# Unequal halves for the 5-block core, other stretches of gather pieces, and a head's queries in parts

**Profiler page.** The page is one execution under the profiler, slowest core; times in us unless marked ns, Lnnn a source line. Parts: engine busy times, 40 slices in busy tenths (PEclk is TensorE's granted clock), DMA queues, the critical chain, the costliest instruction groups (busy, mean ns, idle before and its releaser), DMA issues.

```text
span 623.7 us, 5179 instructions; the slowest of 8 cores (611.6 to 623.7 us)
## 1 busy us (share of the span) xinstructions
PE 445.6 (71%) x1498; PEld 238.5 (38%) x1498; DVE 316.0 (51%) x780; ACT 208.9 (33%) x559; POOL 376.1 (60%) x319
## 2 busy tenths in 40 slices
PE   0799998799978878767765856585647666656565
PEld 0699896565824324224221412141212121212122
DVE  0979267631795866555434444444444333233234
ACT  2534732523244443242224222422232233222224
POOL 1716765000354632877877787777777778777740
PEclk9989999999999989989989997999897979797988
DMA  5974338409999999999899999999999989999994
GB/s 144 288 287 136 105 99 284 154 1 354 339 414 400 339 341 370 332 333 322 264 270 261 282 266 288 263 287 271 283 283 256 285 261 267 268 283 265 292 346 185
DMA packets 39855, 167.87 MB, mean 269 GB/s; under 512 B 5632, under 2 KB 6272, under 8 KB 33664
## 3 DMA queue, kind: packets, MB, share of 16 engines
q0 software_dynamic: 32320, 134.24, 68.1%
q1 hardware_dynamic: 7344, 32.86, 15.6%
q10 hardware_dynamic: 144, 0.26, 0.2%
HBM read 166.81 MB, written 0.52 MB: 268 GB/s over the span
## 4 chain that ended last, share of the span: by engine, by line
POOL 40%; PE 23%; issue 14%; DVE 9%; DMA 8%; ACT 4%; ACTq 1%; DVEq 0%; POOLq 0%
POOL UV L2126 20%; POOL UV L2129 18%; PE PS L611 7%; DMA UV<-uv,IDX 6%; PE PS L1095 3%; PE PS L635 3%; PE PS L623 2%; DVE JUNK L1996 2%; PE PS L694 2%; PE PS L1074 2%; DMA UV<-uv,HALF 2%; PE PS L651 1%; DVE SQ_OF L1511 1%; PE PS L714 1%; DVE XL L1507 1%
## 5 line engine op out<-in xcount | busy, mean ns | idle before, releaser
L1095 PE MATMUL PS<-UV,DIAG 128*128 128x512 f32 x510 | 278.9, 682 | 140.0 <-ACT DIAG L1445 139.4
L1996 DVE SCALAR_TENSOR_TENSOR JUNK<-UV,N 128x1024 f32<-128x1024 f32 x128 | 156.9, 1226 | 222.9 <-DMA UV<-uv,ROW 110.3
L1095 PEld LDWEIGHTS PS<-UV,DIAG 128*128 128x128 f32 x510 | 96.7, 207 | 318.9 <-ACT DIAG L1445 243.7
L2126 POOL DMA_INDIRECT UV<-uv,ROW x116 | 135.9, 1172 | 35.3 <-issue 35.0
L2129 POOL DMA_INDIRECT UV<-uv,HALF x118 | 130.5, 1106 | 42.1 <-issue 35.1
L1437 ACT ACTIVATE GELU<-DOT 128x1 f32<-128x1 f32 x128 | 25.9, 202 | 268.0 <-DVE JUNK L1996 267.9
L2132 POOL DMA_INDIRECT UV<-uv,IDX x38 | 47.7, 1254 | 93.0 <-DVE IDX L1928 53.7
L2051 POOL TENSOR_TENSOR WL<-WRAW,WH 128x512 fp32r<-128x512 f32 x32 | 44.1, 1411 | 45.8 <-ACT WH L1131 45.8
L1445 ACT ACTIVATE DIAG<-consts,COEF 128x128 f32<-128x128 f32 x128 | 51.4, 401 | 4.3
L1440 ACT ACTIVATE COEF<-GELU,GW 128x1 f32<-128x1 f32 x128 | 37.7, 295 | 4.2
L1074 PEld LDWEIGHTS PS<-HWT,WQ_MIXED 128*128 128x128 f32 x224 | 26.0, 192 | 2.4 <-issue 2.4
(11 more groups left out here) (203 smaller groups left out, 502.6 us busy)
## 6 DMA issues: line engine op xcount, KB each, us to landing
WRAW<-w_in SPq DMA_DIRECT2D x18, 512.0 KB, 4.2
WQ_MIXED<-w_q SPq DMA_DIRECT2D x4, 2048.0 KB, 11.4
WO_MIXED<-w_out SPq DMA_DIRECT2D x2, 2048.0 KB, 11.8
WQ_MIXED<-w_in SPq DMA_DIRECT2D x2, 1024.0 KB, 12.3
WDQ_MIXED<-w_in SPq DMA_DIRECT2D x2, 1024.0 KB, 16.3
UV<-uv,HALF POOLq DMA_INDIRECT x118, 6.2
UV<-uv,ROW POOLq DMA_INDIRECT x116, 5.4
WRAW<-w_in SPq DMA_DIRECT2D x4, 256.0 KB, 6.4
```

Of the source, the lines that this page charges most:

```text
L1095: mm = pe.matmul(bank(2 + i), DIAG[n % 4][:, :], UV[n % RING][:, D + i * 512:D + (i + 1) * 512], start=False, stop=n == SLOTS - 1 - i)
L1996: dve.scalar_tensor_tensor(out=JUNK[n % 2][:, :], in0=UV[n % RING][:, 0:D], scalar=1.0, in1=N2[:, :], op0=ALU.mult, op1=ALU.mult, accum_ou ...
L2126: pool.indirect_dma_start(UV[n % RING][:, a * 512:(a + 1) * 512], None, quarter, bass.IndirectOffsetOnAxis(ap=ROW[:, a, n:n + 1], axis=0)) ...
```

**Old kernel.**

| | us |
|---|---|
| median of the timed runs (lowest, highest) | 632.31 (630.52, 632.8) |
| the profiled execution | 625.47 |
| span of its slowest core (4) | 623.7 |

**Computes.**

```python
def peer_ffn(x, w_query, sub_keys, u, v):
    ...
    def one_block(xb):                                   # 128 tokens
        qh = jnp.einsum('td,dhk->thk', xb, wq)           # 8 heads x 256
        s1 = jnp.einsum('thk,hnk->thn', qh[..., :PEER_HALF], sub_keys[:, 0])
        s2 = jnp.einsum('thk,hnk->thn', qh[..., PEER_HALF:], sub_keys[:, 1])
        v1, i1 = lax.top_k(s1, PEER_TOPK)
        v2, i2 = lax.top_k(s2, PEER_TOPK)
        ...                                              # the 16 best of the 256 sums: top_s, idx
        g = jax.nn.softmax(top_s, axis=-1)
        act = jax.nn.gelu(jnp.einsum('thkd,td->thk', u[idx], xb))
        return jnp.einsum('thk,thkd->td', g * act, v[idx])

def reference(x, ...):
    h = x
    for l in range(DEPTH):                               # DEPTH is 1
        n1 = rmsnorm(h, norm_mix_w[l])
        proj = jnp.einsum('bsd,de->bse', n1, w_in[l])    # 7 sections of 512: q, f, i, g of HGRN2, q, k, v of attention
        hg_out = hgrn2_group(...)                        # recurrence over all tokens before
        da_out = diff_attention_group(...)               # attention over all tokens before, masked by chunks of 64
        h = h + jnp.einsum('bse,ed->bsd', jnp.concatenate([hg_out, da_out], -1), w_out[l])
        h = h + peer_ffn(rmsnorm(h, norm_ffn_w[l]), ...)
    return rmsnorm(h, norm_final_w)
```

**Patch.**

- On the core of 5 blocks the first half holds 384 tokens and the second 256, instead of 512 and 128. The places in the buffers stay 512 apart; the widths of the casts, squares, sums and matmuls follow. The attention scores still go in parts of 512 and 128.
- `PACE` on the core of 3 blocks ends at slot 113 instead of 120. On the core of 4 blocks it was 7/3 pieces a slot from slot 19 to 119; it is 15/4 from slot 19 to 28, and one piece from then on.
- On all cores the two halves of a later head's queries and its scores are computed behind slots 7, 9 and 11 of a head, in three parts. Behind slot 7 it was all at once. ScalarE's copy of the queries comes behind slot 10.

```diff
--- before.py
+++ after.py
@@ -44,7 +44,7 @@
 SLOTS = PEER_HEADS * TOPK
 LATE = 2
 
-PACE = {1: (64, 120, 15, 4), 2: (50, 120, 25, 8), 3: (32, 120, 8, 3), 4: (19, 120, 7, 3)}
+PACE = {1: (64, 120, 15, 4), 2: (50, 120, 25, 8), 3: (32, 113, 8, 3), 4: (19, 29, 15, 4)}
 
 
 Q_, F_, I_, G_, DQ_, DK_, DV_ = range(7)
@@ -67,12 +67,18 @@
     return slice(512 * i, 512 * (i + 1))
 
 
+def first_half(tiles):
+
+    return 3 if tiles == 5 else 4
+
+
 class Plan:
 
 
     def __init__(self, tiles):
         self.tiles, self.tokens = tiles, tiles * P
-        self.widths = [512, self.tokens - 512] if tiles > 4 else [self.tokens]
+        self.first = first_half(tiles)
+        self.widths = [self.first * P, self.tokens - self.first * P] if tiles > 4 else [self.tokens]
         self.wide = [max(256, width) for width in self.widths]
         halves = len(self.widths)
         self.short, self.mixed = tiles <= SHORT, tiles in MIXED
@@ -88,7 +94,11 @@
         return (g % HEADS, g // HEADS) if s == F_ else (g // 2, g % 2)
 
     def columns(self, i):
-        return slice(512 * i, 512 * i + self.widths[i])
+        return slice(self.widths[0] * i, self.widths[0] * i + self.widths[i])
+
+    def place(self, t):
+
+        return t // self.first, slice(t % self.first * P, (t % self.first + 1) * P)
 
     def pieces(self, n):
 
@@ -337,8 +347,9 @@
             for h in range(PEER_HEADS):
                 for k in range(TOPK):
                     steps.append(("slot", h * TOPK + k))
-                    if k == TOPK // 2 - 1 and h + 3 < PEER_HEADS:
-                        steps.append(("queries", h + 3))
+                    if h + 3 < PEER_HEADS:
+                        steps += {7: [("query_half", (h + 3, 0))], 9: [("query_half", (h + 3, 1))], 10: [("query_copy", h + 3)],
+                                  11: [("query_scores", h + 3)]}.get(k, [])
                     if (h, k) == (0, TOPK // 2) or (h and k == 2 and h + 1 < PEER_HEADS):
                         steps.append(("weights", h + 1))
             return steps
@@ -552,7 +563,8 @@
                 pe.wait_ge(ssq_done, 1)
                 pe.wait_ge(early_in, 16 * EARLY)
                 for t in range(p.tiles):
-                    mm = pe.matmul(PS[:, 7, 2 * t:2 * t + 2], SSQ[:, t * P:(t + 1) * P], ones[:, 0:2], start=True, stop=True)
+                    i, ts = p.place(t)
+                    mm = pe.matmul(PS[:, 7, 2 * t:2 * t + 2], SSQ[:, half(i)][:, ts], ones[:, 0:2], start=True, stop=True)
                 mm.then_inc(sum_done, 1)
 
             def token_norms(p):
@@ -801,8 +813,8 @@
                             mm = pe.matmul(bank(p.bank(n))[:, 0:p.wide[ts]], w[:, k, h * P:(h + 1) * P], x[:, ts, k, 0:p.wide[ts]],
                                            start=first, stop=last)
                         else:
-                            mm = pe.matmul(bank(p.bank(n)), x[:, g // 4, k, g % 4 * P:(g % 4 + 1) * P], w[:, k, :], start=first,
-                                           stop=last)
+                            i, ts = p.place(g)
+                            mm = pe.matmul(bank(p.bank(n)), x[:, i, k, ts], w[:, k, :], start=first, stop=last)
                     return mm
 
                 def wait_bank(n):
@@ -962,11 +974,11 @@
                     else:
                         pe.wait_ge(at_max, 2 * h)
 
-                    for i, width in enumerate(p.widths):
+                    for i, width in enumerate((512, p.tokens - 512)):
                         for c in range(2):
                             cs = slice(64 * c, 64 * c + 64)
-                            mm = pe.matmul(bank(4 + 2 * c + i)[:, 0:width], DQ[cs, h, :], DK[cs, h, p.columns(i)], start=True, stop=True)
-                            if i == len(p.widths) - 1:
+                            mm = pe.matmul(bank(4 + 2 * c + i)[:, 0:width], DQ[cs, h, :], DK[cs, h, 512 * i:512 * i + width], start=True, stop=True)
+                            if i == 1:
                                 mm.then_inc(at_s, 1)
 
                 def att_turn(h):
@@ -1062,18 +1074,20 @@
                         pe.wait_ge(taken, 1)
                         pe.matmul(key_scores(0, a), QT[0][:, a, :], SUB[0][:, a, :], start=True, stop=True).then_inc(scored, 1)
 
-                def queries(h):
-
-                    if h % 2 == 0:
-                        pe.wait_ge(wq_in[h // 2], 16)
-                    if h >= 2:
-                        pe.wait_ge(q_out, h - 1)
-                    for a in range(2):
-                        ms = slice((h % 2) * 256 + a * P, (h % 2) * 256 + (a + 1) * P)
-                        for k in range(KD):
-                            mm = pe.matmul(tiles(4 + h % 2)[:, a, :], wq[h // 2][:, k, ms], HWT[:, k, :], start=k == 0,
-                                           stop=k == KD - 1)
-                    mm.then_inc(q_done, 1)
+                def query_half(h, a):
+
+                    if a == 0:
+                        if h % 2 == 0:
+                            pe.wait_ge(wq_in[h // 2], 16)
+                        if h >= 2:
+                            pe.wait_ge(q_out, h - 1)
+                    ms = slice((h % 2) * 256 + a * P, (h % 2) * 256 + (a + 1) * P)
+                    for k in range(KD):
+                        mm = pe.matmul(tiles(4 + h % 2)[:, a, :], wq[h // 2][:, k, ms], HWT[:, k, :], start=k == 0, stop=k == KD - 1)
+                    if a == 1:
+                        mm.then_inc(q_done, 1)
+
+                def query_scores(h):
                     if h % 4 == 0:
                         pe.wait_ge(sub_in[h // 4], 16)
                     if h >= 2:
@@ -1082,6 +1096,11 @@
                     for a in range(2):
                         mm = pe.matmul(key_scores(h, a), QT[h % 2][:, a, :], SUB[h // 4][:, 2 * (h % 4) + a, :], start=True, stop=True)
                     mm.then_inc(sc_done, 1)
+
+                def queries(h):
+                    for a in range(2):
+                        query_half(h, a)
+                    query_scores(h)
 
                 def slot(n):
 
@@ -1101,6 +1120,10 @@
                         first_queries()
                     elif what == "queries":
                         queries(n)
+                    elif what == "query_half":
+                        query_half(*n)
+                    elif what == "query_scores":
+                        query_scores(n)
                     elif what == "slot":
                         slot(n)
 
@@ -1282,7 +1305,7 @@
                     act.activation(XH[:, 1, k, 0:p.wide[1]], XRAW[:, 1, k, 0:p.wide[1]], ACT.Copy, scale=mix_w[:, k:k + 1]
                                    ).then_inc(xh, 1)
                 for k in range(KD):
-                    act.activation(SQ[:, k, half(1)], XRAW[:, 1, k, :], ACT.Square).then_inc(sq_done, 1)
+                    act.activation(SQ[:, k, half(1)][:, 0:p.wide[1]], XRAW[:, 1, k, 0:p.wide[1]], ACT.Square).then_inc(sq_done, 1)
                 act.wait_ge(sum_done, 1)
                 act.activation(rstd_col[:, 0:2 * p.tiles], PS[:, 7, 0:2 * p.tiles], ACT.Sqrt, bias=eps, scale=1.0 / D).then_inc(root_done, 1)
                 act.wait_ge(sum_done, 2)
@@ -1658,14 +1681,16 @@
                     low_tokens(k, 0)
                     if k == 0:
                         dve.wait_ge(warm, 1)
-                    link(dve.tensor_tensor(SQ[:, k, half(0)] if k else SSQ[:, half(0)], XRAW[:, 0, k, :], XRAW[:, 0, k, :], ALU.mult))
+                    w0 = slice(0, p.wide[0])
+                    link(dve.tensor_tensor(SQ[:, k, w0] if k else SSQ[:, w0], XRAW[:, 0, k, w0], XRAW[:, 0, k, w0], ALU.mult))
                     if k:
-                        link(dve.tensor_tensor(SSQ[:, half(0)], SSQ[:, half(0)], SQ[:, k, half(0)], ALU.add))
+                        link(dve.tensor_tensor(SSQ[:, w0], SSQ[:, w0], SQ[:, k, w0], ALU.add))
                 for k in range(KD):
                     low_tokens(k, 1)
                 for k in range(1, KD):
                     dve.wait_ge(sq_done, k + 1)
-                    ins = dve.tensor_tensor(SSQ[:, half(1)], (SQ[:, 0, :] if k == 1 else SSQ[:, :])[:, half(1)], SQ[:, k, half(1)], ALU.add)
+                    w1 = slice(512, 512 + p.wide[1])
+                    ins = dve.tensor_tensor(SSQ[:, w1], (SQ[:, 0, :] if k == 1 else SSQ[:, :])[:, w1], SQ[:, k, w1], ALU.add)
                     if k < KD - 1:
                         link(ins)
                     else:
@@ -2188,11 +2213,14 @@
         key_mask[:CHUNK, CHUNK:P] = HIDDEN
         key_mask[:, P + before:] = HIDDEN
         xt, own_rows = rows(laid.T), P + before
-        wide = own_rows if own_rows <= SHORT * P else 512
         x_t = np.zeros((P, KD * T), np.float32)
-        x_t[:, :KD * wide] = xt[:, :, :wide].reshape(P, -1)
-        if own_rows > SHORT * P:
-            x_t[:, KD * wide:] = xt[:, :, wide:].reshape(P, -1)
+        if own_rows <= SHORT * P:
+            x_t[:, :KD * own_rows] = xt[:, :, :own_rows].reshape(P, -1)
+        else:
```

(4 more changed lines are left out.)

**Forecast.** The DMA engines were taken to bound the gathers, with neighbours sharing memory. The terms took the slowest span from 623.7 to about 620.5 us, 3.2 us off 632.3: predicted 629.0 us, range 624.5 to 634.0.

**Outcome.** Run time went down by 1.0%.

The whole change takes 624.33 us, the median of 12 runs (621.93 to 643.44), beside 631.89 us for the kernel before in the same pass (12 runs). The ratio is 0.9896, 95% interval 0.9865 to 0.9927: faster by 1.0%. In a later pass it was 0.9922 (0.9892 to 0.9952; 623.81 against 628.33 us). In some executions single cores, a pair or a die run at a lower granted clock and end up to tens of us later, whatever the kernel; the ratios and the tables leave those out, and the profile shown here is that of the later pass, since the first profiled execution of the changed kernel was such a one.

The account below looks back on a forecast made before the run.

Parts of the forecast that it names:

- The level the sum starts from: Slowest span among the eight cores: 623.7 us falls to about 620.5, so 3.2 us come off 632.3.
- the two late cores: Last to end: the 3-block core 4 at 623.7 us and the 5-block core 7 at 623.3.
- The start of the 5-block core's gather: Key groups save 5 us, seven half-width sums about 2.5; 6 us kept, gather begins near 218 instead of 224.
- The worth of that start: Cores 6 and 7: 6 us earlier moves 2 MB more, about 3 us for the pair.
- The rule under it: Gather stretch: neighbours share the memory, cores 4 and 5 taking 643 GB/s, cores 6 and 7 taking 660.
- Pieces on the 3-block core: Seven slots become whole gathers: 5 us earlier; neighbour core 5 gives back about 4; pair levels near 620.5.
- Pieces on the 4-block core: Ten slots held, 20 us later; 91 slots at about 3.15 instead of 3.3 return 15 to 18 us.
- the hold: 4-block core, ten slots at 3.75 pieces: 5.4 us each instead of 3.3, 20 us later.
- Queries in parts: A burst of 3.6 us is broken up, with gathers queued ahead of it: 0 to 1 us.
- What the pieces are worth in the end: New pieces level cores 4 and 5 near 620.5 us; cores 6 and 7 end near 618 to 620.
- The strongest way to a slower time: 4-block core held to 195 GB/s for 54 us, pair loses 2 to 3 MB: 637 us; slower had 0.11.

**Why the prediction was right in its outcome, and which of its terms were mis-sized.**

The prediction was 629.0 us with a range of 624.5 to 634.0, and faster by over 0.5% as the likeliest. Measured was 631.89 to 624.33 us; the ratio of 0.9896 is 6.6 us of the 632.31 from which the forecast started, twice the 3.2 us forecast. The median itself lies 0.2 us under the range's lower end; the ratio, applied to 632.31, gives 625.7, inside it. The direction came from the right cause. That the size came within the range is in part luck, since most terms missed and their errors partly cancelled.

The main cause: eight cores work apart and the last sets the time, and before the change two stood out, both at 628 us in a pass of 21 executions, of which they set 18: that of 5 blocks and that of 3. The change speeds up each by a part of its own. With unequal halves alone the 5-block core fell from 628.3 to 620.1 us and the time by only 0.2%, since the 3-block core stayed at 628.8. With the new stretches of pieces alone the 3-block core fell to 625.4, the 5-block core stayed at 628.5, and the time fell by 0.2% again. Neither 0.2% is clear of noise. The two together gave 1.2%, as much as the whole change (1.0%). The queries in parts also speed up the 3-block core (to 622.8) and gave 0.5% alone, with the 5-block core left last at 627.8; halves with queries in parts gave 0.8% on another chip. Behind that stands the core of 8 blocks at 621 to 622 us, which no part makes faster; with the queries alone in parts it ended 2.9 us later (618.9 to 621.8), but also 2.1 us later with halves and pieces, which change nothing on it, and why is open.

Point by point:

- The level the sum starts from: mis-sized. The prediction let the slowest span fall from 623.7 to about 620.5 us and took that 3.2 us off a timed median of 632.3. The end was nearly right: 622.4 was the median of the slowest span with the whole change. But 623.7 is from the profiled execution, whose time of 625.47 us is below all twelve timed ones; over 21 executions the median of the slowest span before was 630.7.
- That the two late cores are those of 3 and 5 blocks, and that halves cure the one and pieces help the other: right. It is why neither of these two parts alone could be expected to show much.
- The start of the 5-block core's gather: 6 us earlier was predicted; first gather at 215.6 with the halves alone, 222.1 before, 6.5 less, and 6.1 to 9.8 less over all six profiled executions with the new halves. Errors cancelled in it. The seven sums of the second half gave 1.9 us (each fell from 0.70 to 0.44, not to half), but the casts, squares and sums of the first half are narrower too (1.7 us for a round of the three instead of 2.1), so the matmuls behind them moved from 46.54 to between 40.5 and 41.6 us, 5 us or more and not 2.5. The output projection's weights came 7.0 to 10.1 us earlier. Part of that spread is TensorE's clock behind those sums: from the first of these matmuls to the next weights it took 9.6 to 12.6 us in the six executions and 11.6 before. With the halves alone 2.8 us were then lost to the clock in the output projection (last section); with halves and pieces but whole queries, where it stayed up there, the gather began at 212.3, 9.8 us earlier.
- The worth of that start: 3 us for the pair was the term that was mis-sized most. The prediction turned 6 us into 2 MB and shared them between two neighbours. But the neighbour, with 4 blocks, issued in pieces and was held by GpSimd's issuing, so it could take little of it: the 5-block core kept its rate (345 GB/s before, 347 with the halves alone, 440 to 520 us) and gained 8.2 us at its end, and the neighbour gained nothing. In the profiled executions of one pass this core took 404.3 us from its first gather to its end with the new halves alone, 404.5 with the new pieces alone and 404.8 with the queries alone in parts: the earlier start was carried to the end in full. Beside a neighbour that runs in whole gathers it was not: with halves and pieces this core took 411.7 us from its first gather at 212.3, and ended at 622.7 (median).
- The rule under it, that a pair of neighbours shares a fixed sum, holds only roughly: 643 and 660 GB/s before, 653 and 672 after. And the DMA engines did not bound every core, as the prediction has it: on the 3-block core none of 233 pieces behind the first waited over 0.31 us, so GpSimd's issuing did, with the DMA engines busy for 92 to 94% of the time from 280 to 580 us.
- "HBM Reference" of the Trainium skill, under Specifications (TRN2), has the two cores of a domain (here a pair of neighbours) share its bandwidth, with about 425 GB/s for a core that streams alone and a share of about 358 for each of two. The trace agrees in part: core 1 takes 421 GB/s beside a core held to 198, and two neighbours that both issue whole gathers share evenly, but at 336 GB/s each, not 358.
- Pieces on the 3-block core: 5 us earlier predicted, its neighbour 4 later. Measured with nothing else changed 2.6 earlier and 1.8 later, and on top of halves and queries 4.6 earlier and 6.2 later. Right in sign and nearly in size, though the first two are not clear of noise. One row was misread on the way: the first whole gather at the end went out at 586.8 us and not at 592, which is the fifth.
- Pieces on the 4-block core: 20 us lost in the hold and 15 to 18 returned was the forecast, so a little later in sum, with an end near 618 to 620. It ended 7.4 us earlier alone and at 609 to 610 in the whole change. The loss was oversized. The ten held slots took 52 us for 37 pieces, as forecast, but in that stretch the core moved 272 GB/s with this part alone and 287 with the whole change, not 195, since gathers issued ahead were still landing (14.1 MB is 13.5 slots' worth, and ten were issued); against 328 before that is 2.1 to 2.9 MB, by an estimate 6 to 9 us at 330 GB/s. From 440 to 520 us it ran at 336 GB/s where it had 315. The return itself, 91 slots at 3.15 instead of 3.3 us, multiplies to 13.7 us and not 15 to 18. The core beside it gave up nothing with this part alone (0.2 us), and 2.6 to 2.8 us where it began its gather earlier.
- Queries in parts, 0 to 1 us: wrong for the cores that issue in pieces, and here the reading of the profile failed. The burst was compared with gathers queued ahead. The 5-block core, which issues whole gathers, moved by 0.5 us. The 3-block core ended 5.2 us earlier with this part alone. One burst stood ahead of its first slot in pieces, where GpSimd waited 6.44 us and now 3.07, and from there on GpSimd's issuing is the limit. That wait is shown, also with this one head alone in parts; the core then ended 1.9 us earlier, on another chip. What makes up the rest of the 5.2 us is not shown; behind the first piece no burst cost GpSimd a wait.
- What the pieces are worth in the end: the prediction let them level both pairs. With the pieces as before and halves and queries new, the ratio was 0.9922, that of the whole change beside it, as the core of 8 blocks set most executions of both (5 of 6 and 4 of 6). On that chip this part was not needed.
- The strongest way to a slower time, bandwidth lost in the hold of ten slots, came in small: 663 GB/s for the pair in 235 to 287 us before and 645 with the new pieces, which is 0.9 MB and not 2 to 3. From 440 to 580 us the pair then moved 672 instead of 660, and with this part alone neither core of the pair ended clearly later.

**What to carry to other kernels.**

When cores work apart and the last sets the time, list every core's span over several executions before pricing a change, price it for the core that ends last, and stop at the next one: parts that each show 0.2% gave 1.2% together. Start the sum from the level of those executions, not from that of one profiled execution. Here, work saved early on one core went to that core alone while its neighbour was held by its own issuing. A burst on an engine off the critical path did no harm where gathers were queued ahead, and cost 3.4 us of waiting where it stood ahead of the first slot in pieces, with issuing as the limit from there on.

**What the runs showed of the hardware that was not expected.**

TensorE's clock fell in the output projection of the 5-block core in seven of the eleven profiled executions, with old and new halves alike (three of five and four of six). Windows of that core, 198 to 204 and 204 to 210 us, whole change (columns as above, the clock third from the end):

```profile
198.00:204.00 6.00, 6.00 (x22) 4.82 (x22) 2.71 (x3) 0.59 (x1) 0.00 (x0) 0.72 1.00 339
204.00:210.00 6.00, 6.00 (x41) 5.14 (x41) 3.37 (x6) 1.44 (x3) 0.00 (x0) 1.00 0.97 352
```

and the chain of the same core there:

```profile
196.66 1.14 DVE DA L1868 x4
...
198.50 1.52 PE PS L1028 x4
200.03 1.71 PE PS L1022 x4
201.73 1.12 PE PS L1028 x4
202.85 0.93 PE PS L1034 x4
```

A mean of 0.72 is part of these 6 us at the lower level of 1.2 GHz and part at 2.4: four matmuls take 1.71 us at the one and 0.93 at the other. Ahead of them TensorE had waited 2.9 us for VectorE, as it had in the kernel before, where the matmuls of this step were granted 1.00 throughout. So a wait of the same length ended in either clock. From the first matmul behind it to the first gather it was 14.6 us in the kernel before, 14.7 with halves and pieces and 14.6 with halves and queries, where the clock stayed at 1.00, and 16.2 us with the whole change and 17.4 with the halves alone: 1.6 and 2.8 us on the chain of waits that did not go with any part of the change. The same happened behind the sums of squares. There the three steps from the first matmuls on took 1.28, 1.99 and 2.13 us before, 1.28, 1.54 and 1.11 with the whole change, and 2.07, 2.77 and 2.13 with halves and queries.
